# Mixer B's scan in a two-layer hybrid trunk: stabiliser and causal mask by two single-pass matmuls, norm on three engines, output weights loaded inside the scan

## The chip, the cores and the metric

The kernel runs on one core of one Trainium2 chip. The metric is the device time of one execution in microseconds (us), here as the median of several runs. The profile is one further execution, recorded by the hardware profiler. TensorE is PE in its rows (PEld are its weight loads), VectorE is DVE, ScalarE is ACT, GpSimd is POOL, and SyncE, which issues nearly all DMAs, is SP.

## The reference, cut to what matters

Two layers (`DEPTH` 2) are applied to 128 prompt tokens and 1024 latent tokens of width 1024. Each layer projects its input for three mixers (A: grouped attention, B: the bidirectional mLSTM, C: neighbourhood attention), maps their outputs by one output projection and adds a squared-ReLU MLP. The change is about mixer B and what follows it:

```python
def step(carry, xs):                       # one chunk, one direction
    C, n, m = carry
    ...
    d = jnp.where(causal, b[..., :, None] - b[..., None, :] + ig[..., None, :], -jnp.inf)
    inter = b + m[..., None]
    m_t = jnp.maximum(inter, jnp.max(d, axis=-1))
    w = jnp.einsum('blhd,bshd->bhls', qc, kc) * jnp.exp(d - m_t[..., None])
    w_inter = jnp.exp(inter - m_t)
    num = (jnp.einsum('bhls,bshd->blhd', w, vc)
           + jnp.einsum('bhl,blhk,bhkd->blhd', w_inter, qc, C))
    den = jnp.sum(w, axis=-1) + w_inter * jnp.einsum('blhk,bhk->bhl', qc, n)
    den = jnp.maximum(jnp.abs(den), jnp.exp(-m_t))
    h = num / den.transpose(0, 2, 1)[..., None]
    ...
# h_forward + h_backward, then
def mlstm_output(h, o_pre, out_norm):
    hn = rms_norm(h, out_norm)
    return jax.nn.sigmoid(o_pre) * hn
```

## The kernel before

Tokens lie in nine tiles of 128 (`NT` 9; `PROMPT` is the prompt's tile, `LAT` is 8). The program is a row of sections, each closed by a barrier of all engines; every engine's work in a section is written in a fixed order and tied to the others by semaphores. Per layer the sections are the projection, mixer A, mixer C, `mixer_b` and `tail` (output projection and MLP).

**`mixer_b`** is a scan over 18 items, `work`: items 0 and 1 are the two directions of the prompt, then a forward and a backward tile in turn. From item 10 on (and at item 1) the second direction of a tile is done, so it is `completed`. For item i, TensorE does, in this order: `scores(i + 1)` (four matmuls, L1769, bank i % 2), the spread of the negated stabiliser over the columns (four matmuls against `neg_select`, L1774, bank 2), the state products (L1788), some pieces of the modulation of the following sub-layers (`mods`, L430: a piece is 512 KB of `w_ada` in one of six slots of a ring, and 8 recorded matmuls), then `apply` (L1793) and the state's update (L1799). Gate vectors take their eight pieces as 3, 3 and 2 over three items; behind a column vector it is 0, 4 and 4, and at the item with 0 the row is turned (L447) and taken by ScalarE (L468 or L471). VectorE adds the causal mask to the spread (`mask`, L1900), ScalarE takes the exponential (L1831), VectorE multiplies the scores by it (`weight`, L1907) and finishes the item before (`finish`, L1914 to L1929). ScalarE's order is exponential(i), scaled state products(i) (L1838), what `mods` needs, exponential(i + 1). For a completed tile GpSimd adds the directions, squares and gates, VectorE sums the squares (L1935), GpSimd takes the inverse root and scales. TensorE records an f32 matmul as two rows.

SP loads the pieces as slots come free, spreads the gates over DRAM (`spread_gate`), and last stores the prompt's states (L1974, L1975). The backward results (`b_HB`) lie in `w_raw`, so the output weights can't be there before the next section.

**`tail`** starts with the output weights' loads into `w_raw` (L2097, L2098), three splits of the mixers' results into a high and a low part (ScalarE L2239, L2240; VectorE L2349, L2350), the first two weight pieces' high parts (L2246) and low parts (GpSimd L2325), and then the products (L2178 to L2180).

## Time and profile before

| | us |
|---|---|
| median of 3 runs (3418.91 to 3419.77) | 3419.39 |
| the profiled execution: its time | 3419.87 |
| its span, first to last instruction | 3417.9 |
| scan of layer 0 (section's first matmul to last VectorE result) | 663.7 to 778.5 |
| scan of layer 1 | 2349.2 to 2458.2 |

Over the span TensorE is busy 93%, VectorE 39%, ScalarE 45%, GpSimd 44%; the mean granted TensorE clock is 0.965 of 2.4 GHz. The profile's pages give time by engine, by line and by chain of waits; a row of a timeline merges neighbouring instructions of one kind (x8 is eight of them), its second number is their common duration, and a bracket at its end gives the idle time before it and what ended it. Both scans are 224 us together, or 6.5% of the span.

### The profile page before, as it was taken

The page shows a single profiled execution, that of the slowest core. Times are in us where ns is not written, and L with a number is a line of the kernel's source. Part 1 is how long each engine was busy: PE and PEld are TensorE (multiplying, and loading weights), DVE is VectorE, ACT ScalarE, POOL GpSimd, SP SyncE. Part 2 cuts the span into 40 slices and gives each one's busy share as a digit, 9 for nine tenths or more (in the row PEclk, how much of TensorE's full clock was granted, in tenths as well). Part 3 has the DMA queues.
Part 4 walks back from the last instruction along what each step waited for, and adds up shares of the span by engine and source line. Part 5 has one row for each costly group of instructions (what it writes and reads, how often), then busy time and mean ns, then how long its engine had stood idle before and what let it go on. Part 6 is the DMA issues. An engine that isn't in the chain of part 4 may idle for free. (4 is left out here: it accounts for less than half of the span.)

```text
span 3417.9 us, 50657 instructions
## 1 busy us (share of the span) xinstructions
PE 3193.7 (93%) x19786; PEld 2868.5 (84%) x19786; DVE 1334.4 (39%) x2283; ACT 1524.2 (45%) x2904; POOL 1515.3 (44%) x880
## 2 busy tenths in 40 slices
PE   4999899897899999999979998999699999999998
PEld 2999798776799989989969997987577999999997
DVE  3154377675621141141123435776655113113112
ACT  4223366544544454454442234664355444444443
POOL 1352101145755565565544321021466556556554
PEclk7999899998999999999989998999899999999999
DMA  5223403664534444444431333056344444444443
GB/s 198 62 76 103 132 2 78 192 247 149 171 121 126 142 136 125 146 130 129 142 102 37 86 107 111 2 137 209 127 148 155 129 130 157 127 125 152 136 128 112
DMA packets 357948, 429.43 MB, mean 126 GB/s; under 512 B 35328, under 2 KB 290320, under 8 KB 357200
## 3 DMA queue, kind: packets, MB, share of 16 engines
q1 hardware_dynamic: 357568, 426.07, 40.2%
q8 instruction: 159, 2.61, 0.3%
q14 instruction: 77, 0.63, 0.1%
q10 hardware_dynamic: 144, 0.13, 0.0%
HBM read 375.56 MB, written 50.57 MB: 125 GB/s over the span
## 5 line engine op out<-in xcount | busy, mean ns | idle before, releaser
L2325 POOL TENSOR_TENSOR w_lo<-w_raw,w_hi 128x1024 fp32r<-128x1024 f32 x432 | 1052.7, 2438 | 732.5 <-ACT w_hi L2246 732.4
L2246 ACT CAST w_hi<-w_raw 128x1024 fp32r<-128x1024 f32 x432 | 453.1, 1049 | 923.3 <-PE ps L2196 548.8
L2355 DVE TENSOR_TENSOR u_lo<-mix,u_hi 128x384 fp32r<-128x384 f32 x192 | 265.2, 1381 | 1208.0 <-ACT u_hi L2257 1208.0
L2194 PE MATMUL ps<-h_hi,w_hi 128*128 128x384 f32 x1536 | 519.8, 338 | 2.5 <-ACT mix L2253 2.5
L2196 PE MATMUL ps<-h_hi,w_lo 128*128 128x384 f32 x1536 | 519.1, 338 | 0.0
L2195 PE MATMUL ps<-h_lo,w_hi 128*128 128x384 f32 x1536 | 518.2, 337 | 0.0
L2211 PE MATMUL ps<-w_hi,u_hi 128*128 128x512 f32 x1152 | 456.5, 396 | 0.0
L2213 PE MATMUL ps<-w_hi,u_lo 128*128 128x512 f32 x1152 | 456.2, 396 | 0.0
L2212 PE MATMUL ps<-w_lo,u_hi 128*128 128x512 f32 x1152 | 455.0, 395 | 0.0
L1180 PE MATMUL ps<-h_hi,p_w_hi 128*128 128x384 f32 x960 | 331.1, 345 | 21.7 <-POOL p_w_lo L1394 21.7
L1181 PE MATMUL ps<-h_lo,p_w_hi 128*128 128x384 f32 x960 | 324.4, 338 | 0.0
L1182 PE MATMUL ps<-h_hi,p_w_lo 128*128 128x384 f32 x960 | 324.4, 338 | 0.0
L2194 PEld LDWEIGHTS ps<-h_hi,w_hi 128*128 128x128 f32 x1536 | 290.0, 189 | 11.0 <-issue 2.9
L2195 PEld LDWEIGHTS ps<-h_lo,w_hi 128*128 128x128 f32 x1536 | 290.0, 189 | 8.3
L2196 PEld LDWEIGHTS ps<-h_hi,w_lo 128*128 128x128 f32 x1536 | 289.8, 189 | 0.0
L2213 PEld LDWEIGHTS ps<-w_hi,u_lo 128*128 128x128 f32 x1152 | 216.5, 188 | 52.2
L2212 PEld LDWEIGHTS ps<-w_lo,u_hi 128*128 128x128 f32 x1152 | 216.9, 188 | 43.6
L2211 PEld LDWEIGHTS ps<-w_hi,u_hi 128*128 128x128 f32 x1152 | 217.0, 188 | 43.4
L1394 POOL TENSOR_TENSOR p_w_lo<-w_raw,p_w_hi 128x1024 fp32r<-128x1024 f32 x40 | 95.8, 2397 | 351.0 <-ACT p_w_hi L1289 351.0
L1180 PEld LDWEIGHTS ps<-h_hi,p_w_hi 128*128 128x128 f32 x960 | 182.0, 190 | 23.0 <-POOL p_w_lo L1394 22.5
L1181 PEld LDWEIGHTS ps<-h_lo,p_w_hi 128*128 128x128 f32 x960 | 182.2, 190 | 0.0
L1182 PEld LDWEIGHTS ps<-h_hi,p_w_lo 128*128 128x128 f32 x960 | 181.8, 189 | 0.0
(267 smaller groups left out, 5205.9 us busy)
## 6 DMA issues: line engine op xcount, KB each, us to landing
w_raw<-in_w_ffn_up SPq DMA_DIRECT2D x192, 512.0 KB, 4.0
w_raw<-in_w_ffn_down SPq DMA_DIRECT2D x192, 512.0 KB, 3.3
ring<-in_w_ada SPq DMA_DIRECT2D x80, 512.0 KB, 5.9
w_raw<-in_w_in SPq DMA_DIRECT2D x34, 512.0 KB, 4.0
out_y_sample<-x SPq DMA_DIRECT2D x32, 512.0 KB, 3.0
w_raw<-in_w_out SPq DMA_DIRECT2D x30, 512.0 KB, 3.4
x<-out_y_sample SPq DMA_DIRECT2D x24, 512.0 KB, 4.9
w_raw<-in_w_out SPq DMA_DIRECT2D x36, 256.0 KB, 4.1
```

Source lines behind the costliest of these rows:

```text
L1180: pe.matmul(bank(q, CW), wh[:, k, :], hi[:, k, cc], start=(k == 0), stop=False)
L1181: pe.matmul(bank(q, CW), wh[:, k, :], lo(n)[:, k, :], start=False, stop=False)
L1182: mm = pe.matmul(bank(q, CW), wl[:, k, :], hi[:, k, cc], start=False, stop=(k == KD - 1))
L2194: pe.matmul(ps[:, 6, 0:CW], wh[:, k, :], hi[:, k, cc], start=(k == 0), stop=False)
L2195: pe.matmul(ps[:, 6, 0:CW], wh[:, k, :], lo(n)[:, k, :], start=False, stop=False)
L2196: mm = pe.matmul(ps[:, 6, 0:CW], wl[:, k, :], hi[:, k, cc], start=False, stop=(k == KD - 1))
L2211: pe.matmul(ps[:, b, :], a, w_hi[:, s % 3, cc], start=first, stop=False)
L2212: pe.matmul(ps[:, b, :], a, w_lo[:, s % 3, cc], start=False, stop=False)
L2213: mm = pe.matmul(ps[:, b, :], a_lo, w_hi[:, s % 3, cc], start=False, stop=end)
L2246: act.copy(w_hi[:, i % 3, :], raw[:, i % 3, :]).then_inc(sem("piece_hi"), 1)
L2325: pool.tensor_tensor(w_lo[:, i % 3, :], raw[:, i % 3, :], w_hi[:, i % 3, :].bitcast(F32), ALU.subtract).then_inc(sem("piece_lo"), 1)
L2355: dve.tensor_tensor(u_lo[:, j % 2, m, :], square[:, i % 2, :], u_hi[:, j % 2, m, :].bitcast(F32), ALU.subtract).then_inc(sem("m_u_lo"), 1)
```

## The change

Stabiliser rows are stored as a part rounded to fp32r and a remainder (`MT_high`, `MT_low`), 12 rows of them are loaded, late in mixer C, and in the scan the four f32 matmuls of the spread become two fp32r matmuls of 512 columns, of which the first puts the causal mask into PSUM. The mask operation of VectorE is gone; the exponential reads PSUM, and the next item's spread waits for it instead of for the mask. Three constants are copied to fp32r tiles in the first section. Sums of squares move to ScalarE, the addition of the directions to VectorE, and GpSimd keeps gate, inverse root and scaling. The last two items do no key scaling and no state update. The prompt's states are stored between loads, the gates' store and spread are apart, `b_HB` moves out of `w_raw`, and the first three output weight pieces are loaded at the end of the scan's queue; in `tail` ScalarE does the first weight piece before the first split.

```diff
-        causal = sb("causal_sb", [P, 2, P])
-        neg_select = sb("neg_select_sb", [P, 2, 4, P])
+        causal = sb("causal_sb", [P, 2, P], ctx, F32R)
+        row_select = sb("row_select_sb", [P, 2, 3, P], ctx, F32R)
+        ident_r = sb("ident_rounded", [P, P], ctx, F32R)
...
+                dve.wait_ge(sem("constants_loaded"), 5 * 16)
+                step(dve.tensor_copy(ident_r[:, :], ident[:, :]))
+                step(dve.tensor_copy(causal[:, :, :], causal_given))
+                step(dve.tensor_copy(row_select[:, :, :, :], select_given))
...
+            def load_output_weights(sp, k, loaded):
+                w_out, slot = I["w_out"][l], w_raw[:, k % 3, :]
+                if k % KD < 3:
+                    sp.dma_start(slot[half(0)], w_out[k % KD * HD:(k % KD + 1) * HD, :]).then_inc(loaded, 16)
+                    sp.dma_start(slot[half(1)], w_out[(3 + k % KD) * HD:(4 + k % KD) * HD, :]).then_inc(loaded, 16)
+                else:
+                    r = 640 + (k % KD - 3) * P if k % KD < 6 else 384 + (k % KD - 6) * P
+                    sp.dma_start(slot, w_out[r:r + P, :]).then_inc(loaded, 16)
...
                             in_token_order(MT, M_)
+                            dve_step(dve.tensor_copy(MT_high[:, :], MT))
...
+                            pool.wait_ge(sem("c_tables_ready2"), 1)
+                            pool_step(pool.memset(m_rows[:, :, :].bitcast(F32), 0.0))
+                            pool.sem_inc(sem("m_rows_cleared"), 1)
...
+                            sp.dma_start(m_rows[0:12, :, :].bitcast(F32), stabiliser_dram.rearrange("e d (a b) h s -> (e d a) b (h s)", b=3)).then_inc(sem("b_loaded"), 16)
...
                                 if i >= 1:
-                                    pe.wait_ge(sem("b_masked"), i)
-                                for h in range(4):
-                                    mm = pe.matmul(ps[:, 2, h * P:(h + 1) * P], neg_select[:, d, h, :], m_rows[:, tt], start=True, stop=True)
-                                mm.then_inc(sem("b_stabiliser_spread"), 1)
+                                    pe.wait_ge(sem("b_exp"), i)
+                                pe.matmul(ps[:, 2, :].rearrange("p (h t) -> p h t", h=4), ident_r[:, :], causal[:, d:d + 1, :].to_broadcast([P, 4, P]), start=True, stop=False)
+                                pe.matmul(ps[:, 2, :], row_select[:, d, t // 3, :], m_rows[:, t % 3, :], start=False, stop=True).then_inc(sem("b_masked"), 1)
...
+                                if i >= nw - 2:
+                                    return
...
+                            def square_sums(i):
+                                t = completed[i]
+                                n = order.index(t)
+                                act.wait_ge(sem("b_directions_added"), n + 1)
+                                if n >= 2:
+                                    act.wait_ge(sem("b_out_summed"), n - 1)
+                                for h in range(4):
+                                    part = slice(h * HD, (h + 1) * HD)
+                                    a = act.activation(squares[:, n % 2, part], mix_b[:, t, part], ACT.Square, accum_out=ss[:, t, h:h + 1])
+                                a.then_inc(sem("b_out_summed"), 1)
...
                                 act.wait_ge(sem("b_masked"), i + 1)
+                                if i >= 2:
+                                    act.wait_ge(sem("b_weighted"), i - 1)
                                 for h in range(4):
-                                    a = act.activation(E4[:, i % 2, h * P:(h + 1) * P], E4[:, i % 2, h * P:(h + 1) * P], ACT.Exp,
+                                    a = act.activation(E4[:, i % 2, h * P:(h + 1) * P], ps[:, 2, h * P:(h + 1) * P], ACT.Exp,
...
+                                if i - 2 in completed:
+                                    square_sums(i - 2)
+                            square_sums(nw - 2)
+                            square_sums(nw - 1)
...
-                            def add_directions(i):
+                            def gate_output(i):
                                 t = completed[i]
                                 n = order.index(t)
-                                h, sq = mix_b[:, t, :], squares[:, n % 2, :]
-                                pool.wait_ge(sem("b_item_finished"), i + 1)
-                                pool_step(pool.tensor_tensor(h, h, HB[:, t, :], ALU.add))
-                                if n >= 2:
-
-                                    pool.wait_ge(sem("b_out_summed"), n - 1)
-                                pool.tensor_tensor(sq, h, h, ALU.mult).then_inc(sem("b_out_squared"), 1)
-                                pool.wait_ge(sem("b_out_squared"), n + 1)
-                                pool_step(pool.tensor_tensor(h, h, OG[:, t, 0:256], ALU.mult))
+                                pool.wait_ge(sem("b_directions_added"), n + 1)
+                                pool_step(pool.tensor_tensor(HB[:, t, :], mix_b[:, t, :], OG[:, t, 0:256], ALU.mult))
...
-                            def mask(i):
-                                d, t, c = work[i]
-                                dve.wait_ge(sem("b_stabiliser_spread"), i + 1)
-                                if i >= 2:
-                                    dve.wait_ge(sem("b_weighted"), i - 1)
-                                dve.tensor_tensor(E4[:, i % 2, :].rearrange("p (h t) -> p h t", h=4), ps[:, 2, :].rearrange("p (h t) -> p h t", h=4),
-                                                  causal[:, d:d + 1, :].to_broadcast([P, 4, P]), ALU.add).then_inc(sem("b_masked"), 1)
-
...
-                                a.then_inc(sem("b_state_new"), 1)
+                                if i < nw - 2:
+                                    dve.wait_ge(sem("b_updated"), i + 1)
+                                    st = state_p if t == PROMPT else state
...
+                                    a.then_inc(sem("b_state_new"), 1)
...
-                                dve.sem_inc(sem("b_item_finished"), 1)
-
-                            def sum_squares(t):
-                                n = order.index(t)
-                                dve.wait_ge(sem("b_out_squared"), n + 1)
-                                dve.tensor_reduce(ss[:, t, :], squares[:, n % 2, :].rearrange("p (h d) -> p h d", d=HD), AX.X, ALU.add).then_inc(sem("b_out_summed"), 1)
-
-                            mask(0)
+                                if i in completed:
+                                    dve.tensor_tensor(mix_b[:, t, :], mix_b[:, t, :], HB[:, t, :], ALU.add).then_inc(sem("b_directions_added"), 1)
+
                             for i in range(nw):
                                 weight(i)
-                                if i + 1 < nw:
-                                    mask(i + 1)
                                 if i >= 1:
                                     finish(i - 1)
-                                if i - 2 in completed:
-                                    sum_squares(completed[i - 2])
                             finish(nw - 1)
...
                                 mods.load(sp, c)
                                 if c == 5:
                                     mods.load_rows(sp)
+                                if 12 <= c < 20:
+                                    if c == 12:
+                                        sp.wait_ge(sem("b_state_new"), 2)
+                                    store_state((c - 12) // 4, (c - 12) % 4)
                                 if c in (17, 25):
-                                    mods.spread_gate(sp, mods.gates[c // 25])
-                            sp.wait_ge(sem("b_state_new"), 2)
-                            for d in range(2):
-                                for h in range(4):
-                                    pr, j = h // 2, h % 2
-                                    rows = slice(j * HD, (j + 1) * HD)
-                                    sp.dma_start(O["new_C"][l, d, h], state_p[rows, d, pr, j * VA:j * VA + HD]).then_inc(sem("b_state_stored"), 16)
-                                    sp.dma_start(O["new_n"][l, d, h], state_p[rows, d, pr, j * VA + HD:(j + 1) * VA]).then_inc(sem("b_state_stored"), 16)
+                                    mods.store_gate(sp, mods.gates[c // 25])
+                                if c in (21, 29):
+                                    mods.spread_gate(sp, mods.gates[c // 29])
+                            for k in range(3):
+                                load_output_weights(sp, k, sem("next_w_loaded"))
                             sp.wait_ge(sem("b_state_stored"), 16 * 16)
                             sp.wait_ge(mods.sem("gate_loaded"), 64)
+                            sp.wait_ge(sem("next_w_loaded"), 6 * 16)
...
-                            for t in range(3):
-                                split_high(t)
                             piece_high(0)
+                            split_high(0)
                             piece_high(1)
+                            split_high(1)
+                            split_high(2)
```

**TensorE, item 12, layer 0.** The names are the product's result and operands: L1769 are scores of item 13, L1774 its spread, L1788 state products of item 12. Before:

```order
L1769 MATMUL ps<-hT 128x128 x4
L1774 MATMUL ps<-rows_at_lo_51,neg_select_sb 128x128 x4
L1788 MATMUL ps<-b_first,hT 128x130 x2
L447 MATMUL ps<-ident_sb,mlp_mods_row 128x128 x2
L1793 MATMUL ps<-b_first,b_weights 128x65 x4
L1799 MATMUL ps<-b_first,b_scaled_keys 128x130 x2
```

and after:

```order
L1796 MATMUL ps<-hT 128x128 x4
L1800 MATMUL ps<-causal_sb,ident_rounded 128x512
L1801 MATMUL ps<-m_rows,row_select_sb 128x512
L1814 MATMUL ps<-b_first,hT 128x130 x2
L467 MATMUL ps<-ident_sb,mlp_mods_row 128x128 x2
L1819 MATMUL ps<-b_first,b_weights 128x65 x4
L1827 MATMUL ps<-b_first,b_scaled_keys 128x130 x2
```

Four matmuls of the spread became two wider ones at the same place; nothing else moved here.

**ScalarE, from item 11's row copy to the exponential of item 13, layer 0.** Before, by L1831 (exponential), L1838 (scaled state products) and L471 (the turned row):

```order
L457 COPY mlp_mods_row<-ps 128x256
L1831 ACTIVATE b_exponents<-b_exponents,b_columns 128x128 x4
L1838 ACTIVATE b_inter<-ps,b_columns 128x65 x4
L471 ACTIVATE modT<-ps,mlp_mods_g_preT 128x2 x8
L1831 ACTIVATE b_exponents<-b_exponents,b_columns 128x128 x4
```

and after, where L1864 are the squares of item 10's tile:

```order
L477 COPY mlp_mods_row<-ps 128x256
L1872 ACTIVATE b_exponents<-ps,b_columns 128x128 x4
L1879 ACTIVATE b_inter<-ps,b_columns 128x65 x4
L491 ACTIVATE modT<-ps,mlp_mods_g_preT 128x2 x8
L1864 ACTIVATE b_squares,small<-mix 128x64 x4
L1872 ACTIVATE b_exponents<-ps,b_columns 128x128 x4
```

Four squares stand between the state products of one item and the exponential of the next, which TensorE's next spread now waits for.

**ScalarE, start of the tail, layer 0.** L2246 and L2270 are the weight pieces' high parts, the others are the splits of the mixers' results. Before:

```order
L2239 CAST h_hi<-ps 128x2x128
L2240 CAST h_hi<-mix 128x6x128
L2239 CAST h_hi<-ps 128x2x128
L2240 CAST h_hi<-mix 128x6x128
L2239 CAST h_hi<-ps 128x2x128
L2240 CAST h_hi<-mix 128x6x128
L2246 CAST w_hi<-w_raw 128x1024 x4
```

and after:

```order
L2270 CAST w_hi<-w_raw 128x1024
L2263 CAST h_hi<-ps 128x2x128
L2264 CAST h_hi<-mix 128x6x128
L2270 CAST w_hi<-w_raw 128x1024
L2263 CAST h_hi<-ps 128x2x128
L2264 CAST h_hi<-mix 128x6x128
L2263 CAST h_hi<-ps 128x2x128
L2264 CAST h_hi<-mix 128x6x128
L2270 CAST w_hi<-w_raw 128x1024 x2
```

The first weight piece is now ahead of the splits and the second behind the first split.

## Rows read from the trace of the kernel before

**Rows 1.** Busy time by stretch: us, then PE, PEld, DVE, ACT, POOL busy, PEclk, DMA share, GB/s

```profile
2420.00:2440.00 20.00, 15.78 (x130) 14.77 (x129) 17.87 (x47) 10.31 (x40) 13.63 (x21) 1.00 0.02 2
...
760.00:780.00 20.00, 5.96 (x46) 3.72 (x38) 9.77 (x29) 2.69 (x11) 8.53 (x13) 0.62 0.07 14
```

**Rows 2.** Timeline of TensorE, item 7, layer 0: start, us, engine, line, op

```profile
705.46 1.06 PE L1774 MATMUL ps<-rows_at_lo,neg_select_sb 128*128 128x128 f32 x8
706.35 0.61 PE L1788 MATMUL ps<-b_first,hT 128*128 128x130 f32 x4
706.89 1.50 PE L430 MATMUL ps<-ring,condT 128*32 128x256 f32 x24
708.33 1.11 PE L1793 MATMUL ps<-b_first,b_weights 128*128 128x65 f32 x8
...
709.77 1.05 PE L1769 MATMUL ps<-hT 128*128 128x128 f32 x8
```

**Rows 3.** Timeline of TensorE, 512-column matmuls of the tail, layer 0

```profile
795.01 0.59 PE L2179 MATMUL ps<-w_lo,h_hi 128*128 128x512 f32 x1
795.44 0.40 PE L2180 MATMUL ps<-w_hi,h_lo 128*128 128x512 f32 x1
795.68 0.40 PE L2178 MATMUL ps<-w_hi,h_hi 128*128 128x512 f32 x1
```

**Rows 4.** Timeline of ScalarE: attention of mixer C, then item 12, layer 0

```profile
632.96 0.61 ACT L892 ACTIVATE attn_c_probs<-attn_c_probs,small 128x384 f32<-128x384 f32 x1 [0.41 <-DVE small L925]
...
633.58 0.25 ACT L899 COPY rows_at_lo<-ps 128x128 f32<-128x128 f32 x1
...
734.26 0.94 ACT L1838 ACTIVATE b_inter<-ps,b_columns 128x65 f32<-128x65 f32 x4 [2.20 <-PE ps L1788]
735.07 2.08 ACT L471 ACTIVATE modT<-ps,mlp_mods_g_preT 128x2 f32<-128x2 f32 x8
736.96 1.34 ACT L1831 ACTIVATE b_exponents<-b_exponents,b_columns 128x128 f32<-128x128 f32 x4
```

**Rows 5.** Timeline of TensorE, state products of items 12, 13, 16, layer 0

```profile
733.61 0.61 PE L1788 MATMUL ps<-b_first,hT 128*128 128x130 f32 x4
...
738.37 0.61 PE L1788 MATMUL ps<-b_first,hT 128*128 128x130 f32 x4
...
754.83 0.61 PE L1788 MATMUL ps<-b_first,hT 128*128 128x130 f32 x4
```

**Rows 6.** Timeline of TensorE, state products of items 13 and 16, layer 1

```profile
2424.56 0.61 PE L1788 MATMUL ps<-b_first,hT 128*128 128x130 f32 x4
...
2440.07 0.61 PE L1788 MATMUL ps<-b_first,hT 128*128 128x130 f32 x4
```

**Rows 7.** Timeline of TensorE: the last piece of w_ada, layer 0

```profile
766.04 1.08 PE L430 MATMUL ps<-ring,condT 128*32 128x256 f32 x8 [5.31 <-DMA ring<-in_w_ada]
```

**Rows 8.** Timeline of the DMA queue and of VectorE, end of layer 0's scan

```profile
745.25 11.63 SPq L422 DMA_DIRECT2D ring<-in_w_ada  x6
...
769.98 0.43 DVE L1914 TENSOR_TENSOR b_intra<-ps,b_inter 128x260 f32<-128x260 f32 x1 [6.07 <-PE ps L1793]
...
778.11 0.42 DVE L1959 TENSOR_TENSOR mix<-mix,small 128x256 f32<-128x256 f32 x1 [1.02 <-POOLq L1891]
```

**Rows 9.** Timeline of the tail's first products, layer 0: PE, ACT, POOL, DVE

```profile
780.77 1.08 PE L2141 MATMUL ps<-ident_sb,mix 128*128 128x128 f32 x4 [9.50 <-PEq L170]
...
782.60 0.96 DVE L2349 TENSOR_TENSOR h_lo<-mix,h_hi 128x768 fp32r<-128x768 f32 x1 [4.07 <-ACT h_hi L2240]
...
785.78 1.05 ACT L2246 CAST w_hi<-w_raw 128x1024 fp32r<-128x1024 f32 x1
...
786.90 7.01 POOL L2325 TENSOR_TENSOR w_lo<-w_raw,w_hi 128x1024 fp32r<-128x1024 f32 x3 [8.95 <-ACT w_hi L2246]
...
789.30 0.80 PE L2178 MATMUL ps<-w_hi,h_hi 128*128 128x512 f32 x1 [4.56 <-POOL w_lo L2325]
...
798.72 2.25 DVE L2349 TENSOR_TENSOR h_lo<-mix,h_hi 128x768 fp32r<-128x768 f32 x1 [11.52 <-ACT h_hi L2240]
```

**Rows 10.** Costliest groups, by form: line, engine, op, names, shapes, count, busy us, mean ns

```profile
L583 DVE TENSOR_SCALAR mix<-mix,small 128x1024 f32<-128x1024 f32 x9 | 6.7, 750 | 25.3 <-POOL small L577 25.3
```

More of the change, by code:

```diff
@@ L109, in shape_constants @@
     causal[:, 1] = np.where(s[:, None] >= s[None, :], 0, NEG)
-    neg_select = np.zeros((P, 2, 4, P), f)
+    row_select = np.zeros((P, 2, 3, P), f)
+    for part in range(2):
+        for d in range(2):
+            for a in range(3):
+                row_select[6 * part + 3 * d + a, d, a] = -1
     position = np.zeros((P, NT), f)
@@ L1686, in _ @@
                             pool.sem_inc(sem("c_low_cleared"), 1)
-                            pool_step(pool.memset(m_rows, 0.0))
-                            pool.sem_inc(sem("m_rows_cleared"), 1)
                             pool_step(pool.memset(b_kT[HD:P, :, 0, :], 0.0))
@@ L2018, in loads_before @@
                 def loads_before(i):
-                    return sum(2 if p < 3 * KD and p % KD < 3 else 1 for p in range(i % 3, i + 1, 3))
+                    return sum(2 if p < 3 * KD and p % KD < 3 else 1 for p in range(i % 3 + 3, i + 1, 3))
                 BEGIN = [out_piece(n, KD - 1) + 1 for n in range(3)] + [down_piece(NG * (n + 1) - 1, 1) + 1 for n in range(3)]
```

102 lines of the change are left out of this document (52 added, 50 removed).

## The prediction

> **What bounds the kernel now.** I read the page first: over the span TensorE is the busy engine, and the tail, which holds most of it, is a dense run of matmuls that this change leaves alone. So only the two scans (224 us), their ends and the tail's first microseconds can move. The busy time by stretch comes next: in the scan of layer 1 TensorE, VectorE and GpSimd are all near their limit, while at a scan's end nothing is [rows 1]. Then the timelines, engine by engine.
>
> Most items (0 to 8) are bound by TensorE: spread 0.89 us (705.46 to 706.35), state products 0.54, three pieces 1.44, apply and update 1.44 together, the next scores 0.89 (the length of the spread, four matmuls of the same shape), no idle time between, a period of 5.20 [rows 2]. VectorE has some 4 us of work per item. In the last items of layer 1, without pieces, the period is 15.51 / 3 = 5.17 over items 13 to 15 [rows 6], though TensorE has less to do: VectorE, 17.87 of 20 us busy, holds it [rows 1]. At the end of layer 0 TensorE waits 5.31 us for the last piece of `w_ada` [rows 7], and VectorE's norm of the last two tiles follows [rows 8].
>
> **The change part by part.** All sums are against the profiled execution's time, 3419.87 us, which is 0.5 us above the median of the runs shown.
>
> *The spread.* Eight rows at 0.89 us go; two fp32r matmuls of 512 columns come. At full clock such a matmul starts 0.24 us after the one ahead, at half clock 0.43 [rows 3]. So 0.89 becomes 0.47: 0.42 saved per item while TensorE is the bound. Items 0 to 8: 9 x 0.42 = 3.8 per layer. Items 10 and 11 have four pieces each and are bound by TensorE too: 0.8. The scan's first two spreads run at half clock and save about 0.9 more.
>
> *The new wait.* TensorE's next spread overwrites bank 2 and waits for the exponential. Behind it on TensorE stand the state products, for which ScalarE waits. That closes a loop through ScalarE: state products start; 0.65 us later their scaling (733.61 to 734.26), 0.81 to the next instruction [rows 4, 5]; what `mods` needs; the squares; the exponential (1.34 for four of 128 columns, 1.28 without the turned row just ahead); spread 0.47. Without squares and row copies that is 3.3 us and hidden under 4.78. In item 9 (no pieces, a cheap turned row of 0.4) it is 3.65 against 4.75 before: 1.1 saved, since VectorE's mask no longer delays its state update.
>
> *The squares.* No four 64-column squares with sums are in the trace. The nearest is a 384-column activation with sum: the next activation starts 0.62 us after it (632.96 to 633.58) [rows 4]. The two ends of a square's price are 0.20, the step between the 65-column ones (four in 0.81 to the next instruction), and that 0.62. A 64-column one has the columns of the first and the accumulator read of the second; I take 0.35, so 1.4 for four (ends 0.8 and 2.5). The Trainium skill (ScalarE: Activation LUTs, What ACT_TABLE_LOAD costs) gives 186 ns + 0.833 ns a column for an activation with immediate scale, with 93 ns of overlap; by that, an estimate, one would cost some 0.15 us before its accumulator read, and the sum would gain about 3 us more.
>
> Item 12: 0.65 + 0.81 + 1.9 (the turned row, 735.07 to 736.96 [rows 4]) + 1.4 + 1.28 + 0.05 + 0.47 = 6.56 against 4.76 (733.61 to 738.37) [rows 5]: 1.8 lost, in both layers. Items 13 to 15 of layer 0 took 16.46 (738.37 to 754.83) [rows 5]; now 5.2 (TensorE) + 6.57 (item 14: the row copy waits for four pieces and the bias, ready 3.1 after the start, then copy 0.25, squares 1.4, exponential 1.28, spread 0.5) + 5.07 (cheap turned row) = 16.84: 0.4 lost. In layer 1 they have no pieces: 0.65 + 0.81 + 1.4 + 1.28 + 0.52 = 4.66 each, 14.0 against 15.51 [rows 6]: 1.5 saved. VectorE, relieved of mask and sum and given an addition, has about 3.8 us and hides under it.
>
> *The end of the scan.* Layer 0 before: from item 16's state products (754.83) to the last result (778.11 + 0.42 = 778.53) 23.7 us [rows 5, 8]. The last piece was issued by 756.88 and used at 766.04, 9.2 us later, with 16 small stores issued right behind it [rows 7, 8]. Now those stores are gone from there. The page's list of DMA issues has 5.9 us as the median landing of a piece: I take it at 7.5 after the start instead of 11.2. Then as before 3.8 to the end of `apply` at half clock (766.04 to 769.98 less 0.1 [rows 7, 8]): 11.3. Then VectorE without a state update 1.9, squares 1.4, GpSimd's root 1.5, last scaling 0.6: 16.7. Gain 7.0 (3.3 if the piece lands as late as before). Layer 1 before: from 2440.07 [rows 6] to the scan's end at 2458.2 (the table), 18.1. Now exponential 17 ends at 4.1, weight 4.85, apply 5.9, VectorE's two finishes, one behind the other and both without state update, 8.8, squares 10.3, root 11.9, scaling 12.4: gain 5.7. The output weights (1.5 MB behind the last piece) land before either end, so the section doesn't wait for them.
>
> *The tail's start.* Before: first transpose 780.77, three splits, weight cast 785.78, GpSimd's low part 786.90, first product 789.30: 8.5 us [rows 9]. Now the cast comes first: 1.05, low part 2.34 (7.01 / 3), but products of tile 0 also need `mix_lo` and the third transpose. A VectorE split takes 0.96 alone, and 2.25 where GpSimd's subtraction ran beside it [rows 9]: it ended only after GpSimd's. So tile 0 is ready near 5.1, tile 1 near 7.6, tile 2 near 11.1, and the first round of 18 products ends near 13 instead of at 15.4: 2.4 saved per layer, not 3.4 (ends 1 and 4).
>
> *Costs elsewhere.* Three copies of 1152 columns now stand behind the constants' landing and ahead of the first barrier. A one-input VectorE operation of 1024 columns takes 0.75 [rows 10]; with starts and semaphores 1.2 lost (0.8 to 2). The high and low stabiliser rows add about 0.5 us to VectorE in the projection; TensorE waits for ScalarE alone there (1.5 us in all), so I take 0, up to 1.2. The `m_rows` memset and load move behind the masking of the last tables, some 20 us before SP's wait for `out_done` ends: hidden; without that cover, 2 us. State stores between the pieces add 1.3 us of SP per piece, under a slot's slack of 4 us: 0, up to 1.
>
> Sum. Layer 0: 0.9 + 3.8 + 1.1 + 0.8 - 1.8 - 0.4 + 7.0 + 2.4 = 13.8. Layer 1: 0.9 + 3.8 + 1.1 + 0.8 - 1.8 + 1.5 + 5.7 + 2.4 = 14.4. Less 1.2: 27.0. 3419.87 - 27.0 - 0.5 = 3392.4, say 3393.
>
> **The rivals.** *A, the forecast*: 3393, chance 0.6.
>
> *B, the stream of `w_ada` becomes the bound.* Eight pieces per three items are 4.2 MB in 15.6 us now, 14.3 then. Should the pieces not come faster, items 0 to 11 keep their period (4.6 of gain gone per layer), and the last piece lands late as before (3.7): 3393 + 13 = 3406. For it: piece waits already appear at the ring's end [rows 7]. Against: there is none in the steady items [rows 2]. Half of it gives 3399. Chance of this case 0.2.
>
> *C, the squares are cheap and the tail's start is not held up*: 0.2 us per square saves 0.6 in each bound item and at the ends, about 6, and the tail 2 more: 3385. Chance 0.12.
>
> *D, the clock.* TensorE does less per item and now has gaps of up to 3 us (item 12). Granted clock was 1.00 where it idled 1 us per item, and 0.62 in the stretch with the 5.31 us wait and the section's end [rows 1]. If it falls to 1.2 GHz in the ScalarE-bound items, each microsecond of TensorE work done there costs one more. This is the rival on the other side: it decides once more than 27 us of the scans' some 150 us of work run at half clock, for instance all of items 9 to 17 in both layers (about 60 us of work): 3393 + 45 = 3438. Chance 0.04. The Trainium skill (TensorE: Matmul & The Clock Gate, Why this matters for your kernels) advises against gaps between bursts; by it item 12's gap may cost what this rival says, though the 1.00 beside layer 1's idle items speaks against it.
>
> *E, no change*: gains and losses cancel, ScalarE squares dearer than 0.62 and B together: 3415 to 3425. Chance 0.04.
>
> **How the numbers follow.** A, with the ends of its unknown prices (squares +-4, tail +-3, last piece 3.7, start and projection 2) runs from 3387 to 3400. B lifts the upper end to 3405, C lowers the other to 3385; outside lie the rest of B, D, E and the tip of C, 0.2 together. A measurement of this kernel can tell about 0.2% (7 us) from no change: faster 0.93, same 0.03, slower 0.04.
>
> **What would show it.** After: periods of 4.78 in items 0 to 8; in item 12 TensorE idle some 3 us ahead of the first fp32r matmul, released by ScalarE's exponential; squares at 0.35 each; the last piece used within 7 us of its issue; tail products from 5 us after the section's start; the first `w_ada` issue 1.2 us later. I am wrong if the steady items wait for `w_ada`, if the granted clock falls inside the scan, or if the squares cost over 0.6.

## The result, and the profile after

| | before | after |
|---|---|---|
| median (lowest to highest), 11 runs each | 3419.77 us (3416.96 to 3424.04) | 3412.58 us (3408.46 to 3419.61) |
| span of the profiled execution | 3417.9 us | 3406.7 us |

The ratio is 0.9979, 95% interval 0.997 to 0.9989: the change makes the kernel 7 us faster, where I forecast 27 (3393) with a range from 3385 to 3405. The sign was right. The time lies outside the range, beyond B's 3406 and short of E's 3415 to 3425.

**Where the time went.** I cut each scan at the starts of TensorE's score matmuls ("scores n" are those of item n, issued while item n - 1 is in hand) and at the tail's first transpose. Differences of the two profiled executions, beside the forecast's terms:

| stretch | before | after | change | forecast |
|---|---|---|---|---|
| first instruction to scan of layer 0 | 663.66 | 663.98 | +0.3 | +1.2 |
| scores 0 to 5, layers 0 / 1 | 25.29 / 25.60 | 22.46 / 22.42 | -2.8 / -3.2 | -2.6 |
| scores 5 to 9 | 20.82 / 21.14 | 28.41 / 28.89 | **+7.6 / +7.8** | -1.7 |
| scores 9 to 12 | 15.60 / 15.60 | 14.48 / 13.71 | -1.1 / -1.9 | -1.9 |
| scores 12 to 17 | 27.68 / 26.74 | 28.10 / 26.93 | +0.4 / +0.2 | +1.8 / -0.1 |
| scores 17 to the tail's first transpose | 27.72 / 21.80 | 21.98 / 15.93 | -5.7 / -5.9 | -7.0 / -5.7 |
| from there to the next scan / the end | 1568.44 / 957.81 | 1564.66 / 954.75 | -3.8 / -3.1 | -2.4 |

The sum is 11.2 us less for these two executions. One line has the wrong sign: between scores 5 and scores 9 each layer lost over 9 us against the forecast. Together that is more than the whole miss of these two executions (11.2 us gained of 27.0).

What the other steps gave can be read first. TensorE's timeline of an early item of layer 0, to be held against [rows 2] (start, duration, engine, line, operation and tiles; in brackets the idle time before and what ended it):

```profile
672.12 1.05 PE L1796 MATMUL ps<-hT 128*128 128x128 f32 x8
672.93 0.47 PE L1800 MATMUL ps<-causal_sb,ident_rounded 128*128 128x512 f32 x1
673.25 0.40 PE L1801 MATMUL ps<-m_rows,row_select_sb 128*128 128x512 f32 x1
673.48 0.61 PE L1814 MATMUL ps<-b_first,hT 128*128 128x130 f32 x4
674.02 1.50 PE L450 MATMUL ps<-ring,condT 128*32 128x256 f32 x24
675.45 1.11 PE L1819 MATMUL ps<-b_first,b_weights 128*128 128x65 f32 x8
676.39 0.67 PE L1827 MATMUL ps<-b_first,b_scaled_keys 128*128 128x130 f32 x4
```

The next scores start at 676.90: a period of 4.78, as forecast, against 5.20. The two single-pass matmuls take 0.55 (672.93 to 673.48) in place of the spread's 0.89. Then the same timeline, its rows with a wait from 690 to 719:

```profile
691.48 0.66 PE L450 MATMUL ps<-ring,condT 128*32 128x256 f32 x8 [2.08 <-DMA ring<-in_w_ada]
705.95 0.64 PE L450 MATMUL ps<-ring,condT 128*32 128x256 f32 x8 [1.55 <-DMA ring<-in_w_ada]
711.25 0.64 PE L450 MATMUL ps<-ring,condT 128*32 128x256 f32 x8 [0.74 <-DMA ring<-in_w_ada]
712.84 0.64 PE L450 MATMUL ps<-ring,condT 128*32 128x256 f32 x8 [0.96 <-DMA ring<-in_w_ada]
717.95 0.64 PE L450 MATMUL ps<-ring,condT 128*32 128x256 f32 x8 [0.56 <-DMA ring<-in_w_ada]
```

TensorE waits for pieces of `w_ada` in the middle of the scan. Before, its longest such wait ahead of the scan's end was 0.19 us. SP's queue shows what was put among them:

```profile
679.49 0.33 SPq L442 DMA_DIRECT2D ring<-in_w_ada  x1
679.86 0.52 SPq L1987 DMA_DIRECT2D out_new_C<-b_first  x1
680.42 0.60 SPq L1988 DMA_DIRECT2D out_new_n<-b_first  x1
681.06 0.58 SPq L442 DMA_DIRECT2D ring<-in_w_ada  x1
...
686.48 0.68 SPq L1987 DMA_DIRECT2D out_new_C<-b_first  x1
687.20 1.96 SPq L1988 DMA_DIRECT2D out_new_n<-b_first  x1
689.20 0.60 SPq L442 DMA_DIRECT2D ring<-in_w_ada  x1
```

The pieces issued between 679 and 712 us, and how long they took to land, after (the first two rows) and before (the last two):

```profile
L442 SPq DMA_DIRECT2D ring<-in_w_ada x14: 327/584/2775, 679.5 to 710.6; - x14
DMA to landing us min/median/max: 4.0/10.3/13.4
```

```profile
L422 SPq DMA_DIRECT2D ring<-in_w_ada x14: 328/373/1804, 681.6 to 707.6; - x14
DMA to landing us min/median/max: 3.6/5.4/7.4
```

And the DMA engines in the same 33 us: the row by stretch (busy time of PE, PEld, DVE, ACT and POOL, granted clock, DMA busy share, GB/s) and the count of packets, of after, and then of before:

```profile
679.00:712.00 33.00, 28.51 (x266) 21.76 (x258) 16.13 (x52) 13.41 (x58) 7.56 (x12) 0.90 0.98 202
DMA packets 3081, 6.66 MB, mean 202 GB/s; under 512 B 1488, under 2 KB 1496, under 8 KB 3078
```

```profile
679.00:712.00 33.00, 33.00 (x354) 27.69 (x352) 23.59 (x69) 13.31 (x50) 9.89 (x15) 1.00 0.80 293
DMA packets 2679, 9.66 MB, mean 293 GB/s; under 512 B 320, under 2 KB 336, under 8 KB 2674
```

Nearly full engines (0.98) moved a third fewer bytes than engines that were idle a fifth of the time. There are 1168 more packets under 512 bytes: the 16 state stores of the layer are 1024 of them, 512 rows of 256 bytes (`new_C`) and 512 elements of 4 bytes (`new_n`). But these small packets do not themselves fill the engines. The traces record the time of every packet. In this stretch of after, all those of 4 and of 256 bytes took 27.5 us together, of 517 in all; the loads' packets of 4 KB took nearly all the rest, 308 ns each in the mean against 177 before. 95 of them took over 1 us (187 us together, the longest 5.9), and before not one did.

Not all that TensorE loses between scores 5 and scores 9 is waiting. In layer 0 its waits for pieces are 5.3 us there. The granted clock of 0.90 means some 6.6 of the 33 us at half clock, an estimate, and so about 3.3 us of work lost behind the waits.

### The profile page after: what moved, and what is told of

The parts are those of the page before. It is cut to its first block and busy times, and to the rows that moved or that the text cites. A ratio compares the mean times of both kernels' runs of the same rounds, so it can differ in the third digit from the quotient of the medians.

```text
span 3406.7 us, 50217 instructions
## 1 busy us (share of the span) xinstructions
PE 3184.4 (93%) x19554; PEld 2852.5 (84%) x19554; DVE 1309.0 (38%) x2230; ACT 1536.7 (45%) x3048; POOL 1495.4 (44%) x848
## 5 line engine op out<-in xcount | busy, mean ns | idle before, releaser
L2270 ACT CAST w_hi<-w_raw 128x1024 fp32r<-128x1024 f32 x432 | 453.1, 1049 | 924.5 <-PE ps L2220 544.5
```

The source lines that it names most:

```text
L2270: act.copy(w_hi[:, i % 3, :], raw[:, i % 3, :]).then_inc(sem("piece_hi"), 1)
```

## The experiments

Theory S: the stores of the prompt's states among the pieces starve TensorE. Rival R (my case B): the pieces can't come at the faster pace of 4.78 us per item, whoever else uses the queues. Rival L, for the rest of the miss: ScalarE's loop with the squares.

**All stores behind the output weights.**

```diff
-                                if 12 <= c < 20:
-                                    if c == 12:
-                                        sp.wait_ge(sem("b_state_new"), 2)
-                                    store_state((c - 12) // 4, (c - 12) % 4)
...
                             for k in range(3):
                                 load_output_weights(sp, k, sem("next_w_loaded"))
+                            sp.wait_ge(sem("b_state_new"), 2)
+                            for d in range(2):
+                                for h in range(4):
+                                    store_state(d, h)
```

> The changed kernel with its 16 state stores per layer behind the output weights' loads, none between the pieces of w_ada. Theory S (the stores between the pieces are what starves TensorE in items 5 to 8): the pieces issued 15 to 50 us into the scan land in a median of 5 to 6.5 us instead of 10.3, TensorE's waits for them in items 5 to 8 vanish (5.9 us in layer 0, 6.2 in layer 1), the stretch from scores 5 to scores 9 takes 19 us instead of 28.4 and 28.9, some 9 us less per layer. Against it the stores end after the scan of layer 0, by some 4 us. Time 3395 to 3401. Theory R (pieces can't come at the faster pace of 4.77 us per item, whoever else uses the queues): the waits stay, only up to 2 us per layer go, time 3408 to 3416.

Measured: 3397.57 us, ratio 0.9935 (0.9921 to 0.995). Scores 5 to 9 take 19.08 and 19.09 us, there is no wait for a piece there, and the pieces land in a median of 5.8. The stream runs faster than in this stretch before the change, 332 GB/s against 293:

```profile
679.00:712.00 33.00, 33.00 (x349) 26.26 (x348) 20.45 (x70) 15.54 (x67) 8.15 (x13) 1.00 0.92 332
DMA packets 3022, 10.94 MB, mean 332 GB/s; under 512 B 347, under 2 KB 363, under 8 KB 3018
```

So S holds and R falls. The price at the end is larger than expected: scores 17 to the first transpose take 30.75 us in layer 0 instead of 21.98, since 16 issues on SP now stand behind the weights, the last at 770.62 us.

**Which of the stores.** Two mirror images: 8 of the stores stay between the pieces, the other 8 go behind the weights. The diff is that of `new_n` last (the argument 0 stores `new_C` alone, 1 `new_n` alone); in its mirror image 0 and 1 are exchanged.

```diff
-                                    store_state((c - 12) // 4, (c - 12) % 4)
+                                    store_state((c - 12) // 4, (c - 12) % 4, 0)
...
+                            for d in range(2):
+                                for h in range(4):
+                                    store_state(d, h, 1)
```

> The changed kernel with only the 8 stores of new_n per layer (64 elements of 4 bytes each) behind the output weights; the 8 of new_C (64 rows of 256 bytes) stay between the pieces. Within theory S: if each small packet costs alike, half of the 18 us of stall go: scores 5 to scores 9 take some 24 us, time about 3404. If the 4-byte ones cost it, nearly all goes: 19 to 20 us, time 3396 to 3400. Theory R: 3408 to 3416.

> The mirror of the last one: the 8 stores of new_C per layer behind the output weights, the 8 of new_n between the pieces. Within theory S: if each small packet costs alike, some 24 us from scores 5 to scores 9 and about 3404; if the 4-byte ones cost it, the stretch stays at 27 to 28.5 us and the time at 3411 to 3415. Theory R: 3408 to 3416.

Measured: with `new_n` last 3391.85 us, ratio 0.9918 (0.9905 to 0.9932), scores 5 to 9 in 19.09 and 19.10. With `new_C` last 3408.32, ratio 0.9965 (0.9954 to 0.9977), and 27.90 and 31.15. Both times lie 3 to 4 us below what I expected for costly 4-byte elements, and 31.15 lies above its 28.5; but of the two cases only this one fits, as equal packets would have given some 24 us in both kernels. The stretch rows of the two, `new_n` last first:

```profile
679.00:712.00 33.00, 33.00 (x350) 26.61 (x350) 21.38 (x71) 15.03 (x65) 8.14 (x13) 1.00 0.95 337
DMA packets 3676, 11.13 MB, mean 337 GB/s; under 512 B 989, under 2 KB 1005, under 8 KB 3671
```

```profile
679.00:712.00 33.00, 28.53 (x266) 22.53 (x265) 17.81 (x59) 11.51 (x50) 7.53 (x12) 0.88 0.96 213
DMA packets 2580, 7.04 MB, mean 213 GB/s; under 512 B 862, under 2 KB 870, under 8 KB 2577
```

About as many small packets above the kernel with none (989 and 862 against 347), and all of the stall is with the 4-byte ones. What one costs, as an estimate: without stores the engines were busy 0.92 x 33 x 16 = 486 us for 10.94 MB, 44.4 per MB. With `new_n` alone among the pieces they were busy 507 us, of which 7.04 MB explain 313: 194 us over 512 elements is 0.38 us each. The packet records show where this time stands: 91 of the loads' 4 KB packets took over 1 us there, 177 us together, against 8 such packets and 9 us with `new_C` alone. The 4-byte packets themselves took 21 ns in the mean. So a write costs little in its own packet and much in the packets of others. With `new_C` alone the same sum leaves 8 us for 512 rows, 0.02 each, and the records have 18 ns for each. Over 16 engines 0.38 x 512 is 12 us of the stream's time per layer, against some 9 of stall. The Trainium skill (DMA: Bandwidth & Descriptors, Why small descriptors are slow) gives a fixed overhead of about 3 cycles per packet, 27% for one of 256 bytes. The trace has more, but still little: 18 ns for 256 bytes against a median of 159 for 4 KB is 1.8 times as long per byte. What the 4-byte writes do to the loads is far beyond any overhead of their own, and there the measurement decides.

**Count of transfers or of elements.** The same elements in two transfers per layer instead of eight.

```diff
+                            def store_n(j):
+                                rows = slice(j * HD, (j + 1) * HD)
+                                sp.dma_start(O["new_n"][l].rearrange("d (q j) r o -> j r d (q o)", j=2)[j], state_p[rows, :, :, j * VA + HD]).then_inc(sem("b_state_stored"), 16)
...
+                                    if c in (13, 17):
+                                        store_n(c // 17)
```

> The changed kernel with the same 512 four-byte elements of new_n per layer, still between the pieces (behind pieces 13 and 17), but in 2 transfers of 256 elements instead of 8 of 64. If each 4-byte element costs time on the DMA engines, the stall of items 5 to 8 stays: that stretch takes 27 to 30 us, time 3408 to 3414. If it is the count of transfers and of their issues on SP (up to 2.85 us each), it falls to 20 to 22 us, time 3394 to 3399.

Measured: 3407.98 us, ratio 0.9961 (0.9947 to 0.9976); scores 5 to 9 in 29.86 and 25.82, the latter a little under the 27 expected. The stall stays, so it is not the count of transfers or of SP's issues.

**Half of them.** `new_n` of the forward direction between the pieces, of the backward one last.

```diff
+                                    if c < 16:
+                                        store_state(0, c - 12, 1)
...
+                            for h in range(4):
+                                store_state(1, h, 1)
```

> The changed kernel with 4 of the 8 stores of new_n per layer between the pieces (12 to 15) and 4 behind the output weights. If the cost goes by the count of 4-byte elements, half of the delay of the stream comes back; as the ring of pieces absorbs some of it, the stretch from scores 5 to scores 9 takes 20 to 25 us and the time is 3394 to 3403. If it comes from each transfer's mere presence at this point (a fixed cost), it is 27 to 29 us and 3406 to 3412.

Measured: 3400.36 us, ratio 0.9948 (0.9934 to 0.9961); 24.95 and 24.07 us against 19.1 without and 28 to 31 with all eight. Together with the two transfers above, this says that the cost goes by the count of elements, roughly, as the stall itself varies by several us.

**Reads of 4 bytes.** `new_n` last, and the same pattern in the other direction among the pieces.

```diff
+                                    q = c - 12
+                                    sp.dma_start(small[half(q % 2), 200 + q:201 + q], I["state_n"][l, q // 4, q % 4]).then_inc(sem("b_scratch_loaded"), 16)
```

> The version with new_n's stores last, and 8 additional transfers per layer between pieces 12 to 19 that do the reverse: 64 elements of 4 bytes each from memory (the given state_n) into an unused column of the scratch tile in SBUF. If a 4-byte element costs the DMA engines time among the pieces whichever way it goes, the stall of items 5 to 8 comes back (26 to 30 us from scores 5 to scores 9, time 3404 to 3412). If only 4-byte writes to memory do, the stretch stays at 19 to 20.5 us and the time at 3391 to 3396.

Measured: 3395.14 us, ratio 0.9932 (0.9919 to 0.9946); scores 5 to 9 take 19.91 and 19.88 us, 0.8 more than without the reads, and scores 9 to 12 another 1.4 and 1.0 more, with waits of at most 0.8 for a piece; 2 us per layer instead of the 9 that the writes cost. There are no fewer small packets than in the changed kernel (1594 against 1488):

```profile
DMA packets 4009, 10.01 MB, mean 303 GB/s; under 512 B 1594, under 2 KB 1610, under 8 KB 4005
```

In the packet records, 8 of the loads' packets took over 1 us here. So nearly all of the harm belongs to writes of 4 bytes to memory, not to 4-byte packets as such. A rival stays untested: the 64 elements of a store lie side by side in 256 bytes of memory, and no run tells whether it is their size that does it, or that so many writes go to the same place.

**The stores alone, in the kernel before.** Is the faster pace needed for the harm?

```diff
+                                if 12 <= c < 20:
+                                    if c == 12:
+                                        sp.wait_ge(sem("b_state_new"), 2)
+                                    d, h = (c - 12) // 4, (c - 12) % 4
+                                    pr, j = h // 2, h % 2
+                                    rows = slice(j * HD, (j + 1) * HD)
+                                    sp.dma_start(O["new_n"][l, d, h], state_p[rows, d, pr, j * VA + HD:(j + 1) * VA]).then_inc(sem("b_state_stored"), 16)
```

> The kernel before, with one thing of the change alone: the 8 stores of new_n per layer moved from behind the last piece of w_ada to between pieces 12 to 19. If the 4-byte stores delay the pieces whatever the pace of the items, pieces issued meanwhile land in 9 to 12 us instead of 5.4, TensorE waits for them in items 5 to 8 here too, and the stretch from scores 5 to scores 9 goes from 20.8 and 21.1 to 26 to 29 us: 12 to 16 us slower in all, less about 2 for the shorter end of layer 0's scan: 3428 to 3434. If only the shorter items of the changed kernel make them harmful (rival: pace and stores together), the slower items of before hide most of it: 3416 to 3422.

Measured: 3444.01 us, ratio 1.0068 (1.0053 to 1.0084), 24 us slower and more than I expected. Scores 5 to 9 take 34.83 and 32.59 us; the longest wait in its timeline:

```profile
713.56 1.08 PE L430 MATMUL ps<-ring,condT 128*32 128x256 f32 x8 [7.04 <-DMA ring<-in_w_ada]
```

It needs no faster items. The profiled execution accounts for 19 of the 24 us; where the rest of the median comes from I did not find.

**The squares.** ScalarE's four squares between the exponential and the scaling, where it waits for TensorE anyway.

```diff
                                 a.then_inc(sem("b_exp"), 1)
+                                if i - 2 in completed:
+                                    square_sums(i - 2)
...
-                                if i - 2 in completed:
-                                    square_sums(i - 2)
```

> The changed kernel with ScalarE's four squares put between an item's exponential and its scaling of the state products, where ScalarE idles 1.27 us anyway, instead of behind the scaling, ahead of the next exponential. Theory L (the squares, 0.97 us for four, lie on the loop exponential, spread, state products, scaling, squares, exponential in items 12 to 17): TensorE's wait for the exponential goes from 2.50 to about 1.5 in item 12 and from 0.86, 0.77 and 0.37 to 0 in the later ones: 2 us less per layer, time 3407 to 3410. Rival: the loop is held by VectorE or the pieces there and the squares only move idle time: the same within 1 us, 3411 to 3414.

Measured: 3416.15 us, ratio 0.999 (0.9978 to 1.0002): as a time, a miss, not told from the kernel before. In the trace the step itself is as expected. ScalarE in item 12 of the changed kernel, from the scaling to the next exponential, with TensorE's wait:

```profile
737.78 2.08 ACT L491 ACTIVATE modT<-ps,mlp_mods_g_preT 128x2 f32<-128x2 f32 x8
739.67 0.32 ACT L1864 ACTIVATE b_squares<-mix 128x64 f32<-128x64 f32 x1
739.82 0.27 ACT L1864 ACTIVATION_READ_ACCUMULATOR b_squares<-mix 128x1 f32 x1
...
740.63 1.20 ACT L1872 ACTIVATE b_exponents<-ps,b_columns 128x128 f32<-128x128 f32 x4
```

```profile
741.88 0.50 PE L1800 MATMUL ps<-causal_sb,ident_rounded 128*128 128x512 f32 x1 [2.50 <-ACT b_exponents L1872]
```

and the same item with the squares moved:

```profile
740.52 2.08 ACT L491 ACTIVATE modT<-ps,mlp_mods_g_preT 128x2 f32<-128x2 f32 x8
742.42 1.21 ACT L1872 ACTIVATE b_exponents<-ps,b_columns 128x128 f32<-128x128 f32 x4
743.41 0.36 ACT L1864 ACTIVATE b_squares<-mix 128x64 f32<-128x64 f32 x1
```

```profile
743.68 0.53 PE L1800 MATMUL ps<-causal_sb,ident_rounded 128*128 128x512 f32 x1 [1.55 <-ACT b_exponents L1872]
```

The wait falls by 0.95, the price of four squares (739.67 to 740.63 is 0.96, 0.24 each). Scores 12 to 17 take 25.04 and 23.08 us instead of 28.10 and 26.93, which is more than the squares, and the four pieces right behind the wait say why. First the changed kernel, then this one:

```profile
742.99 3.52 PE L450 MATMUL ps<-ring,condT 128*32 128x256 f32 x32
```

```profile
744.81 1.93 PE L450 MATMUL ps<-ring,condT 128*32 128x256 f32 x32
```

Behind the gap of 2.50 us the granted clock was 0.50 from 743.2 to 746.6, and the pieces took 1.6 us longer. Behind the gap of 1.55 it stayed at 1.00. So most of the 3.1 us in layer 0 is this wait and its clock. Scores 5 to 9, which the edit does not touch, take 29.98 and 33.93 in this execution: the stall by the 4-byte writes varies by several us and hides what the edit gives.

**The order at the tail's start.** `new_n` last, and the three splits ahead of the two casts as before.

```diff
-                            piece_high(0)
-                            split_high(0)
-                            piece_high(1)
-                            split_high(1)
-                            split_high(2)
+                            for t in range(3):
+                                split_high(t)
+                            piece_high(0)
+                            piece_high(1)
```

> The changed kernel with new_n's stores last, and with the tail's first ScalarE instructions in the order of before: three splits of mix, then two casts of output weights. The output weights are still loaded in the scan. If the new order alone brings what I put at the tail's start (2.4 us per layer), the first product starts some 8.5 us after the section's first transpose instead of 5.0, and the time is 4 to 5 us above the 3392 of new_n last: 3396 to 3397. If it brings nothing, since VectorE's low parts set the pace of both: 3391 to 3393.

Measured: 3395.19 us, ratio 0.993 (0.9916 to 0.9945) against 0.9918 with the new order. The intervals overlap, so only the timelines tell the orders apart. The new one, from the changed kernel, and then the old one of this run:

```profile
779.41 1.09 PE L2165 MATMUL ps<-ident_sb,mix 128*128 128x128 f32 x4 [7.01 <-PEq L173]
784.06 0.69 PE L2165 MATMUL ps<-ident_sb,mix 128*128 128x128 f32 x2 [3.56 <-DVE h_lo L2375]
784.40 0.78 PE L2202 MATMUL ps<-w_hi,h_hi 128*128 128x512 f32 x1
```

```profile
772.29 1.09 PE L2170 MATMUL ps<-ident_sb,mix 128*128 128x128 f32 x4 [6.96 <-PEq L173]
775.48 0.69 PE L2170 MATMUL ps<-ident_sb,mix 128*128 128x128 f32 x2 [2.09 <-DVE h_lo L2379]
780.73 0.80 PE L2207 MATMUL ps<-w_hi,h_hi 128*128 128x512 f32 x1 [4.57 <-POOL w_lo L2354]
```

The first product comes 5.0 us after the first transpose instead of 8.4, close to the 8.5 of [rows 9]; the medians, 3395.19 and 3391.85, differ by 3.3 for both layers together.

**The two mends together.** `new_n` in two transfers behind the output weights, and the squares early.

> The changed kernel with both mends: new_n in 2 transfers per layer behind the output weights' loads, and ScalarE's squares between the exponential and the scaling of the state products. The version with new_n last took 3392. The squares' move took 3.1 and 3.9 us off the stretch from scores 12 to scores 17, and six fewer issues after the scan of layer 0 save up to 1.5: expected 3383 to 3387. If gaps at the ends eat the squares' gain (the last piece of layer 0 lands no earlier), 3387 to 3391.

Measured: 3384.79 us, ratio 0.99 (0.9883 to 0.9917), the middle of what was expected, 28 us below the changed kernel. The scan up to the tail's first transpose takes 102.3 and 94.6 us, after 117.1 and 110.9 before the change and 115.4 and 107.9 with it.

**The last pieces earlier.** On top of that, the last vector's pieces as 2, 3 and 3.

```diff
-                        cuts_ = (0, 0, 4, 8) if v - 1 in mods.columns else (0, 3, 6, 8)
+                        cuts_ = (0, 2, 5, 8) if v == 5 else (0, 0, 4, 8) if v - 1 in mods.columns else (0, 3, 6, 8)
```

> The combined version with the last vector's eight pieces in layer 0 spread over items 15, 16 and 17 as 2, 3 and 3 instead of 0, 4 and 4, so that the last piece's buffer comes free some 3 us earlier. In the combined version TensorE waited 3.22 us for that piece. Expected: that wait goes to under 1 us, item 15 gets 1 to 2 us longer (its pieces wait for the turned row of the vector before), net 0 to 2 us off the 3385: 3383 to 3386.

Measured: 3385.71 us, ratio 0.9904 (0.9891 to 0.9918). In the trace the wait for the last piece (3.22 us) is gone, item 15's pieces wait 1.33, and the scan of layer 0 takes 99.1 us instead of 102.3; in the medians the two kernels can't be told apart.

## Why the prediction was wrong

**The step that failed** is one sentence under "Costs elsewhere": "State stores between the pieces add 1.3 us of SP per piece, under a slot's slack of 4 us: 0, up to 1." I priced them by the time that SP needs to issue them (the trace of before has each store's issue at some 0.6), and not by what their packets do to the DMA engines that carry the pieces. SP's own cost was indeed no more than a small part: 1.7 us per piece in layer 0, and with the eight `new_n` transfers merged into two the stall stayed. The price is 12 us of DMA time per layer (the estimate above), nearly all of it in packets of the loads that took over 1 us. TensorE lost 9.3 and 9.5 us against the forecast, in waits for pieces (5.3 and 6.2) and at half clock behind them. Taking `new_n` away from between the pieces moves the median from 3412.6 to 3391.9, within 2 us of the forecast of 3393. That it comes so near is partly luck: in that kernel's trace scores 12 to 17 took 1.5 and 3.0 us less than forecast, the end of layer 0 took 2.8 more, and the first scan started 4.0 later than before instead of 1.2. What I had at hand and did not use was the kernel's text: a transfer of 0.2 KB to 64 partitions is 64 elements of 4 bytes. The trace of before even had a hint: the one piece with the stores right behind it took 9.2 us to its use, where the median piece landed in 5.9. I counted that as a gain at the end, where the stores went away, and not as a cost at the place to which they went.

**Rival B** had the right symptom, waits for pieces in items 0 to 11, and the wrong mechanism: 332 to 337 GB/s at the faster pace show that the stream could follow. As I had tied its price to the period only (at most 4.6 per layer), it ended at 3406, short of what happened. So the range was too narrow for a cause that I had not priced.

**The spread**: right. 4.78 us per item where nothing disturbs, and 13.70 instead of 15.60 from scores 9 to 12 in the kernels without the stall, the 1.9 forecast.

**ScalarE's loop**: the mechanism right, the size off. In item 12 TensorE waits 2.50 us, released by the exponential (forecast 3). A square costs 0.24 us, not 0.35. The Trainium skill's figure (ScalarE: Activation LUTs, What ACT_TABLE_LOAD costs), which the prediction turned into some 0.15 us before the accumulator read, fits the 0.15 from a square's start to its read's (739.67 to 739.82). With squares at 0.24, case C's condition (0.2) was nearly met for this part; without the stall, scores 12 to 17 of layer 1 took 23.67 us (`new_n` last), 3.1 less than before where I had 0.1 less. The start from [rows 1] was loose, without a term resting on it: of the three engines called near their limit only VectorE was (17.87 of 20 us); GpSimd had 13.63 and TensorE 15.78.

**The scan's end**: 5.7 and 5.9 against 7.0 and 5.7. My landing at 7.5 in layer 0 was not worked out; issue at 756.88 and the median of 5.9 give 7.95 from 754.83, and a gain of 6.5. The last piece of layer 0 was issued by 762.85 and used at 769.21, 6.4 us, within the 7 foretold. Yet TensorE still waited 3.84 for it, as it, too, had come to the end sooner:

```profile
769.21 0.64 PE L450 MATMUL ps<-ring,condT 128*32 128x256 f32 x8 [3.84 <-DMA ring<-in_w_ada]
```

**The tail's start**: the first product 5.0 us after the section's start, as foretold. The differences of the profiled stretches, 3.8 and 3.1, also hold what else varies in 950 to 1570 us. The medians of the two orders give 3.3 for both layers together, less than the 4.8 forecast, within the ends of 1 and 4 per layer.

**The startup**: the first `w_ada` issue came 0.2 us later (7.97 against 7.77), not 1.2. VectorE's three copies take 1.15 us, but they end at 7.07, and the barrier had stood there to 7.77 already:

```profile
5.92 0.23 DVE L352 CAST ident_rounded<-ident_sb 128x128 fp32r<-128x128 f32 x1 [1.76 <-DMA bias_select_sb<-in_bias_select]
6.18 0.29 DVE L353 CAST causal_sb<-ring 128x256 fp32r<-128x256 f32 x1
6.51 0.56 DVE L354 CAST row_select_sb<-ring 128x768 fp32r<-128x768 f32 x1
```

**The clock** (D): granted 0.90 in the stretch with the stall, 1.00 in the same stretch once the writes were gone. There it fell behind TensorE's waits for pieces, a consequence and not the cause. But D also came true in small, where it was placed, and my sum had nothing for it. Eight of the kernels, the changed one among them, have a gap of 2.49 or 2.50 us in item 12 in both layers, and in 11 of these 16 scans the granted clock fell from 1.00 to 0.50 at the gap's end or right behind it. The three with the squares early have 1.55, and in none of their 6 scans did it fall there. So the squares had a second price, 1.6 us in layer 0 of the changed kernel. D's 45 us was also not its own rule, by which 60 us of work at half clock cost 60.

## What to carry to other kernels

When a transfer moves into a stream that something waits for, price its packets, not its issue: write out how many elements of how many bytes it has, and in which direction, and ask what they do to the packets beside them. Stores of single 4-byte elements belong where no stream runs, behind the last load that is waited for, in few transfers. Short work on an engine that lies on a loop costs nothing in the gap in which that engine waits for the loop's other half; here this was the place between the exponential and the scaling. A gap on the busiest engine can cost more than its length, if the clock falls behind it.

## What the runs showed of the hardware

- 512 writes of 4 bytes to memory, issued among 512 KB loads on SP's queue, raise the loads' median landing from 5.4 to over 10 us and cost the DMA engines an estimated 0.38 us each, nearly all of it in some 90 packets of the loads that take over 1 us; 512 rows of 256 bytes cost 0.02 each, and 512 reads of 4 bytes some 2 us of a scan in all.
- The writes themselves land quickly where little else runs: in the kernel before, each `new_n` store of 64 elements in 4.0 to 6.9 us. What in a 4-byte write holds up the loads around it stays open, and also whether it does so where the elements do not lie side by side.
- Four squares of 64 columns with accumulated sums take 0.96 us on ScalarE.
- Behind a gap of 2.50 us in TensorE's work (changed kernel, item 12, layer 0) the granted clock was 0.50 and four pieces took 3.52 us; behind one of 1.55 in the same place it was 1.00 and they took 1.93.
